# Expert result rows packed by expert counts and scattered by Pool's indirect DMAs, in a two-layer hybrid MoE kernel

## What was changed

The experts' result rows lie one after another in `ysd`, packed by the counts of the 16 experts (4096 rows in all). Each tile of 128 result rows is scattered by an indirect DMA of Pool with a list `yrow`; rows past an expert's count get an index out of bounds and are skipped. A spare expert's rows go to the places after its expert's 384. The zeroing is gone, the last tile's store is no longer in two halves, and SP issues only ring loads. Pool stores the tiles of expert n-1 after the row gathers (and direct weights) of n+2 and before a spare's weights. VectorE works out the lists from prefix sums of the counts.

```diff
@@ -23,7 +23,7 @@
-NROW = 16 * XROWS + 128 * (NSP + 1)
+NROW = 2 * S_LEN
...
-NZY = -(-(NROW - NE * CAP) // 512)
+SKIP = float(2 * NROW)
...
-            V.memset(zt[:], 0.0).then_inc(*dv_init.up('zt'))
...
-        def sp_zero(n):
-            j = NE * CAP // 128 + n * 4
-            k = min(4, NROW // 128 - j)
-            if n == 0:
-                Y.wait_ge(*dv_init.at('zt'))
-            Y.wait_ge(*pe_conv.at(2 + n, 0))
-            Y.dma_start(out=ysd[j * 128:(j + k) * 128, :].rearrange("(p a) (q d) -> p (a q) d", p=128, d=512),
-                        in_=zt[:].unsqueeze(1).to_broadcast([128, 2 * k, 512])).then_inc(*d_zy.up(n))
-
         def sp_B(l):
-            if l == 0:
-                for n in range(NZY):
-                    sp_zero(n)
             sp_rows(l, 0)
...
             sp_load_w(l, 2)
-            for n, e in enumerate(seq):
-                for a in range(tiles_of[e]) if e < NE else ():
-                    i = ysr.slot(l, e, a)
-                    halves = 2 if e == NE - 1 else 1
-                    Y.wait_ge(*dv_ys.at(l, e, a))
-                    for q in range(halves):
-                        if q == halves - 1:
-                            Y.wait_ge(*act_ys.at(l, e, a))
-                        w = D // halves
-                        Y.dma_start(out=ysd[e * CAP + a * 128:e * CAP + (a + 1) * 128, q * w:(q + 1) * w],
-                                    in_=ysb[:, i, q * w:(q + 1) * w]).then_inc(*d_y[i].up(*((l, e, a, 'half') if q < halves - 1 else y_key(l, e, a))))
-                    ysr.done((l, e, a), d_y[i])
-                if n + NBR < NEX:
-                    sp_load_w(l, n + NBR)
+            for n in range(NBR, NEX):
+                sp_load_w(l, n)
 
         last_row = G.to_reg(S_LEN - 1)
+        last_y = G.to_reg(NROW - 1)
         last_own, last_w16 = G.to_reg(ND * 768 - 1), G.to_reg((NE - ND) * 768 - 1)
 
...
         def pool_spare_y(l, e):
-            if e == NE and l == 0:
-                G.wait_ge(*d_zy.at(NZY - 1))
             i = ysr.slot(l, e, 0)
             G.wait_ge(*dv_ys.at(l, e, 0))
             G.wait_ge(*act_ys.at(l, e, 0))
             G.indirect_dma_start(ysd, bass.IndirectOffsetOnAxis(ov0[:, 1, e - NE:e - NE + 1], 0), ysb[:, i, :],
-                                 None).then_inc(*d_yo[e - NE].up(l))
+                                 None, bounds_check=last_y, oob_is_err=False).then_inc(*d_yo[e - NE].up(l))
             ysr.done((l, e, 0), d_yo[e - NE])
+
+        def pool_store_y(l, e):
+            if e >= NE:
+                pool_spare_y(l, e)
+                return
+            for a in range(tiles_of[e]):
+                i = ysr.slot(l, e, a)
+                G.wait_ge(*dv_ys.at(l, e, a))
+                G.wait_ge(*act_ys.at(l, e, a))
+                G.indirect_dma_start(ysd, bass.IndirectOffsetOnAxis(yrow[:, a, e:e + 1], 0), ysb[:, i, :],
+                                     None, bounds_check=last_y, oob_is_err=False).then_inc(*d_y[i].up(*y_key(l, e, a)))
+                ysr.done((l, e, a), d_y[i])
 
         def pool_B(l):
             if l == 1:
@@ -938,10 +923,11 @@
                     pool_load_x(l, n + 2)
                     if n and direct(l, seq[n + 2]):
                         pool_own_w(l, seq[n + 2])
-                    if seq[n + 2] >= NE:
-                        pool_spare_w(l, seq[n + 2])
-                if n and seq[n - 1] >= NE:
-                    pool_spare_y(l, seq[n - 1])
+                if n:
+                    pool_store_y(l, seq[n - 1])
+                if n + 2 < NEX and seq[n + 2] >= NE:
+                    pool_spare_w(l, seq[n + 2])
+            pool_store_y(l, seq[NEX - 1])
             G.wait_ge(*pe_dn.at(l, seq[NEX - 3], tiles_of[seq[NEX - 3]] - 1, 1))
             for c in range(NC8):
                 G.dma_start(out=wpg[:, c, :], in_=w_pg[l].rearrange("(c p) n -> p c n", p=128)[:, c, :]).then_inc(*d_wc.up())
...
-            if l == 0:
-                A.wait_ge(*d_zy.at(NZY - 1))
...
+            V.tensor_tensor_scan(out=inc[:], data0=ones16[:], data1=n16[:], initial=0.0, op0=ALU.mult,
+                                 op1=ALU.add).then_inc(*r.up())
+            V.wait_ge(*r.now())
+            V.tensor_tensor(out=off[:], in0=inc[:], in1=n16[:], op=ALU.subtract).then_inc(*r.up())
+            V.tensor_tensor(out=unused[:], in0=rowid[:].unsqueeze(2).to_broadcast([128, 4, 16]),
+                            in1=n16[:].unsqueeze(1).to_broadcast([128, 4, 16]), op=ALU.is_ge).then_inc(*r.up())
+            V.wait_ge(*r.now())
+            V.scalar_tensor_tensor(out=unused[:], in0=unused[:], scalar=SKIP, in1=rowid[:].unsqueeze(2).to_broadcast([128, 4, 16]),
+                                   op0=ALU.mult, op1=ALU.add).then_inc(*r.up())
+            V.wait_ge(*r.now())
+            V.tensor_tensor(out=unused[:], in0=unused[:], in1=off[:].unsqueeze(1).to_broadcast([128, 4, 16]),
+                            op=ALU.add).then_inc(*r.up())
+            V.wait_ge(*r.now())
+            V.tensor_copy(out=yrow[:], in_=unused[:]).then_inc(*r.up(l, 'yrow'))
 
 
         def dv_ids(l):
             r = dv_rt
+            t3 = tmp[:].rearrange("p t g e -> p t (g e)")
             for k in range(2):
-                V.tensor_tensor(out=Xe[:, k], in0=A12[:, k], in1=eid.unsqueeze(1).to_broadcast([128, 16, 16]),
+                V.tensor_tensor(out=t3, in0=A12[:, k], in1=off[:].unsqueeze(1).to_broadcast([128, 16, 16]),
                                 op=ALU.mult).then_inc(*r.up())
-            V.wait_ge(*r.now())
-            for k in range(2):
-                V.tensor_reduce(out=se2[:, k], in_=Xe[:, k], axis=AX.X, op=ALU.add).then_inc(*r.up())
-            V.tensor_scalar(out=ok2[:], in0=sf[:], scalar1=float(CAP), scalar2=None, op0=ALU.is_gt).then_inc(*r.up())
-            V.wait_ge(*r.now())
-            V.tensor_scalar(out=ov2[:], in0=se2[:], scalar1=float(128 - CAP), scalar2=float((NE - 1) * CAP), op0=ALU.mult,
-                            op1=ALU.add).then_inc(*r.up())
-            V.wait_ge(*r.now())
-            V.tensor_tensor(out=ov2[:], in0=ov2[:], in1=ok2[:], op=ALU.mult).then_inc(*r.up())
-            V.wait_ge(*r.now())
-            V.tensor_scalar(out=ok2[:], in0=sf[:], scalar1=float(XROWS), scalar2=None, op0=ALU.is_le).then_inc(*r.up())
-            V.wait_ge(*r.now())
+                V.wait_ge(*r.now())
+                V.tensor_reduce(out=se2[:, k], in_=t3, axis=AX.X, op=ALU.add).then_inc(*r.up())
+                V.wait_ge(*r.now())
 
         def dv_slots(l):
             r = dv_rt
-            V.scalar_tensor_tensor(out=sf[:], in0=se2[:], scalar=float(CAP), in1=sf[:], op0=ALU.mult, op1=ALU.add).then_inc(*r.up())
-            V.wait_ge(*r.now())
-            V.tensor_scalar(out=sf[:], in0=sf[:], scalar1=dump1[:], scalar2=None, op0=ALU.subtract).then_inc(*r.up())
-            V.wait_ge(*r.now())
-            V.tensor_tensor(out=sf[:], in0=sf[:], in1=ov2[:], op=ALU.add).then_inc(*r.up())
-            V.wait_ge(*r.now())
-            V.tensor_tensor(out=sf[:], in0=sf[:], in1=ok2[:], op=ALU.mult).then_inc(*r.up())
-            V.wait_ge(*r.now())
-            V.tensor_scalar(out=sf[:], in0=sf[:], scalar1=dump[:], scalar2=0.0, op0=ALU.add, op1=ALU.max).then_inc(*r.up())
-            V.wait_ge(*r.now())
-            V.tensor_scalar(out=sf[:], in0=sf[:], scalar1=float(NROW - 1), scalar2=None, op0=ALU.min).then_inc(*r.up())
+            V.scalar_tensor_tensor(out=sf[:], in0=sf[:], scalar=-1.0, in1=se2[:], op0=ALU.add, op1=ALU.add).then_inc(*r.up())
             V.wait_ge(*r.now())
             V.tensor_copy(out=slots[:].rearrange("p i k -> p k i"), in_=sf[:]).then_inc(*r.up(l, 'slots'))
 
...
             V.tensor_scalar(out=va[:], in0=ov[:, 1, :], scalar1=pid, scalar2=None, op0=ALU.is_gt).then_inc(*r.up())
-            V.tensor_scalar(out=rw[:], in0=ov[:, 0, :], scalar1=128.0, scalar2=float(NE * CAP), op0=ALU.mult,
-                            op1=ALU.add).then_inc(*r.up())
-            V.wait_ge(*r.now())
-            V.tensor_scalar(out=rw[:], in0=rw[:], scalar1=pid, scalar2=None, op0=ALU.add).then_inc(*r.up())
+            V.tensor_scalar(out=rw[:], in0=ov[:, 2, :], scalar1=pid, scalar2=None, op0=ALU.add).then_inc(*r.up())
             V.wait_ge(*r.now())
             V.tensor_tensor(out=rw[:], in0=rw[:], in1=va[:], op=ALU.mult).then_inc(*r.up())
             V.wait_ge(*r.now())
-            V.tensor_scalar(out=va[:], in0=va[:], scalar1=-1.0, scalar2=1.0, op0=ALU.mult, op1=ALU.add).then_inc(*r.up())
-            V.tensor_scalar(out=odump[:], in0=ovi, scalar1=float(NSP), scalar2=128.0, op0=ALU.min, op1=ALU.mult).then_inc(*r.up())
-            V.wait_ge(*r.now())
-            V.tensor_scalar(out=odump[:], in0=odump[:], scalar1=dump[:], scalar2=None, op0=ALU.add).then_inc(*r.up())
-            V.wait_ge(*r.now())
-            V.tensor_tensor(out=va[:], in0=va[:], in1=odump[:], op=ALU.mult).then_inc(*r.up())
```

(30 more changed lines are left out.)

## What the kernel has to compute

```python
def hier_moe(xn, ...):                       # xn: rms_norm(h), T = 2048 tokens per core, D = 1024
    ...
    weights = g_w * e_w                      # (T,2): top-1 of 4 groups, top-2 of its 4 experts
    expert_id = g_idx * EXPERTS_PER_GROUP + e_idx
    combine = jnp.sum(one_hot(expert_id, 16) * weights[..., None], axis=1)
    for e in range(16):                      # expert width 512
        hdn = jax.nn.silu(xf @ w_gate[e]) * (xf @ w_up[e])
        y = y + combine[:, e:e + 1] * (hdn @ w_down[e])

for i in range(2):
    h = h + (conformer_conv if i == 0 else moba_attention)(rms_norm(h, g_mix[i]), ...)
    h = h + hier_moe(rms_norm(h, g_ffn[i]), ...)
    h = h + jax.nn.sigmoid(rms_norm(h, g_ple[i]) @ ple_w_gate[i]) * (p[i] @ ple_w_proj[i])
```

## Where the time went without the edit

| what | us |
|---|---|
| median of 3 runs (2017.38 to 2022.1) | 2019.13 |
| the profiled execution, own time | 2019.82 |
| its span (core 3, the slowest) | 2018.8 |
| PE busy | 1685.4 |
| DVE busy / ACT busy / POOL busy | 957.9 / 814.3 / 439.6 |
| layer 0 expert stage, about | 460 to 820 |
| layer 1 expert stage, about | 1553 to 1870 |

### Its profile

One profiled execution on the slowest core, in us unless ns is written; L12 is line 12 of the kernel. 1 busy time (PEld: TensorE's weight loads), 2 busy tenths in 40 slices (PEclk: granted clock), 3 DMA queues, 4 the chain that ended last, 5 costly groups with the idle time before them and its releaser, 6 DMA issues.

```text
span 2018.8 us, 35387 instructions; the slowest of 8 cores (1997.2 to 2018.8 us)
## 1 busy us (share of the span) xinstructions
PE 1685.4 (83%) x11754; PEld 948.5 (47%) x11754; DVE 957.9 (47%) x1776; ACT 814.3 (40%) x1350; POOL 439.6 (22%) x469
## 2 busy tenths in 40 slices
PE   5897857867989769588889999999894999998688
PEld 1343312334545436454346666666442555554643
DVE  3586845662433213266754454453355343322375
ACT  2331246432212112156657777776232222222163
POOL 0002023313211332444300100000002111231455
PEclk9898969987999879799889999999997999999799
DMA  8999999888999999838999999999017699999742
GB/s 163 175 112 112 138 129 128 198 178 213 259 266 272 222 237 268 266 125 112 114 118 113 129 119 116 115 113 127 7 42 239 210 311 308 293 323 271 245 150 110
DMA packets 90435, 360.66 MB, mean 179 GB/s; under 512 B 13523, under 2 KB 14163, under 8 KB 67968
## 3 DMA queue, kind: packets, MB, share of 16 engines
q0 software_dynamic: 45120, 190.25, 59.2%
q1 hardware_dynamic: 44544, 166.88, 25.6%
q10 hardware_dynamic: 576, 1.05, 0.2%
HBM read 421.66 MB, written 160.96 MB: 289 GB/s over the span
## 4 chain that ended last, share of the span: by engine, by line
PE 65%; DMA 10%; DVE 8%; issue 7%; ACT 7%; POOL 1%; SPq 1%; DVEq 0%; ACTq 0%; another core or an unknown queue 0%; POOLq 0%
PE ps L1104 15%; PE ps L1117 7%; PE ps L2172 5%; DMA ysd<-ysb 5%; PE ps L593 4%; PE ps L1935 4%; PE ps L1892 3%; PE ps L610 3%; PE ps L2291 3%; PE ps L2238 2%; PE ps L2268 2%; PE ps L2196 2%; PE ps L1084 2%; DMA h<-xT 2%; PE ps L2243 2%
## 5 line engine op out<-in xcount | busy, mean ns | idle before, releaser
L1104 PE MATMUL ps<-xTT,ring 128*128 128x384 bf16 (+1 forms) x2304 | 374.0, 325 | 42.0 <-DMA ring<-w_moe,ov 14.7
L1104 PEld LDWEIGHTS ps<-xTT,ring 128*128 128x128 bf16 x2304 | 222.9, 102 | 192.3 <-issue 63.0
L2342 ACT ACTIVATE pt<-ps,cst_s 128x512 bf16<-128x512 f32 (+1 forms) x352 | 196.1, 587 | 82.3 <-PE ps L2243 48.7
L1576 DVE TENSOR_TENSOR hdn<-ps,sgs 128x384 bf16<-128x384 f32 (+1 forms) x144 | 75.1, 527 | 270.9 <-PE ps L1104 218.7
L1117 PE MATMUL ps<-ring,hdn 128*128 128x512 bf16 x800 | 179.7, 381 | 4.2 <-DVE hdn L1576 4.2
L1216 ACT ACTIVATE sgs<-ps 128x384 f32<-128x384 f32 (+1 forms) x144 | 66.4, 468 | 234.4 <-PE ps L1104 185.6
L523 POOL DMA_DIRECT2D w<-w_moe x78 | 40.5, 521 | 508.2 <-PE ps L2243 205.7
L1935 PE MATMUL ps<-xgC,wpg 128*128 128x512 bf16 x512 | 125.4, 389 | 15.8 <-DVE xgC L2012 14.0
L1587 DVE COPY ysb<-ps 128x512 f32<-128x512 f32 x100 | 69.2, 692 | 143.1 <-DMA ysd<-ysb 56.3
L1226 ACT COPY ysb<-ps 128x512 f32<-128x512 f32 x100 | 58.6, 586 | 193.9 <-PE ps L1117 107.4
L593 PE MATMUL ps<-xgA,w 128*128 128x512 bf16 x512 | 122.7, 395 | 8.9 <-DVE xgA L502 6.5
(11 more groups left out here) (272 smaller groups left out, 2707.7 us busy)
## 6 DMA issues: line engine op xcount, KB each, us to landing
w<-w_moe POOLq DMA_DIRECT2D x78, 1024.0 KB, 31.9
ring<-w SPq DMA_DIRECT2D x78, 1024.0 KB
ysd<-ysb SPq DMA_DIRECT2D x90, 512.0 KB
ring<-w_moe POOLq DMA_DIRECT2D x18, 1024.0 KB, 27.6
ysd<-zt SPq DMA_DIRECT2D x4, 2048.0 KB, 127.4
xr<-xrow SPq DMA_DIRECT2D x32, 256.0 KB, 2.8
yT<-h SPq DMA_DIRECT2D x32, 256.0 KB
h<-xT SPq DMA_DIRECT2D x28, 256.0 KB, 13.8
```

What stands on the lines that cost most here:

```text
L1104: mm = T.matmul(PS[b][:, 0:n], lhsT=wsl(l, e, j, k, hc * 128, 128), rhs=xTT[:, m % 2, k, 0:n], start=k == 0, stop=k == NC8 - 1)
L1576: V.tensor_tensor(out=hdn[:, mi % 2, hc, 0:n], in0=PS[psr.slot('gu', l, e, hc, 1)][:, 0:n], in1=sgs[:, sgsr.slot(l, e, hc), 0:n], op=ALU.m ...
L2342: ex = A.activation(out=pt_[:, s, a:z], in_=PS[psr.slot('s', hh, i)][:, a:z], func=AF.Exp, bias=cst[:, CO['ab'] + hh * 17 + d:CO['ab'] + h ...
```

## Timing with the edit

The edit cost 2.9% of the run time.

The change makes the kernel slower: 2075.76 us (median of 4 runs, 2070.02 to 2081.7) against 2018.26 us (median of 4 runs, 2010.33 to 2022.1), a ratio of 1.0288 with a 95% interval of 1.0249 to 1.0327. The profiled execution took 2070.02 us; its slowest core is core 6, with a span of 2069.0 us. In the profile of before the slowest was core 3, and core 6 took 2011.5 us. The ratios in this document leave out runs in which some of the cores ran at a lower clock, while the medians given beside them do not, so the ratio is the measure.

What follows compares the result with a forecast made beforehand. The prediction took TensorE to be held up by memory traffic in the first expert stage and by its own work in the second. 2019 + 0 + 5 + 40 + 2 = 2066, less some 11, gave 2055 us, range 2020 to 2085.

Steps and rivals of the forecast that it cites:

- The tail: At each expert stage's end, loads issued behind the last store delay the first gather 20 us per layer, 40 us in all.
- The stores behind direct weights: Layer 0's three long store waits keep their cause on Pool's queue: between -20 and +20 us, likeliest nothing.
- fewer bytes against a stricter order: In layer 0's three store waits, a third fewer result bytes offsets Pool's in-order queue: likeliest nothing.
- Stores behind spare experts' weights: In Pool's queue, a store caught behind a spare expert's weight gathers costs perhaps 5 us.
- Zeroing: The stores of zeros are on no wait of layer 0's chain, so removing them gains nothing.
- List arithmetic: DVE's added work on counts, some ten short operations, costs 2 us.
- Given back later: The later, denser gathers of results give back some 11 us.
- The rival: Layer 0's store waits, freed from ring loads, shrink two thirds, 52 us; tail costs 25: 1992 us; faster 0.14.

## Afterwards

### Why the prediction was right on the direction and wrong on the parts

**Main cause.** The stores moved into Pool's DMA queue, where weights and loads stand ahead of what is needed first. With the stores alone on Pool, as plain copies, the kernel took 2082.34 us (ratio 1.0291), as slow as with the whole change (1.0288). With two orders in that queue turned round and nothing else, result tiles stored ahead of the directly loaded weights, and the gate, projection and pT loads issued before the stores of the last two experts, the ratio was 0.9973 (0.9938 to 1.0007). The cost is neither bytes nor the scatter: the bytes fell by 28.8 MB and the DMA engines' busy share in a stretch of layer 0's expert stage from 97% to 74%, while the waits grew.

**The tail, forecast at 40 us: right mechanism, too large.** The step was that the gate, projection and pT loads come behind the last store and the first gather of results behind them, 20 us in each layer. The mean gap between the last down product and the first routing product grew from 15.9 to 29.7 us in layer 0 and from 18.3 to 30.2 us in layer 1, 25.7 us together. The size, 20 us for each layer, came from landing times of 17.0 and 30.0 us in the kernel before, where these loads run beside ring loads and stores. With the expert stage over, gate weights land in 8.7 us and pT in 18.1 us, as core 6 of the kernel after shows:

```profile
wpg<-w_pg POOLq DMA_DIRECT2D x16, 256.0 KB, 8.7
ptb<-pT POOLq DMA_DIRECT2D x4, 512.0 KB, 18.1
```

Issued early again, these loads gave back the gaps (14.5 and 14.9 us) and brought the ratio to 1.0131, about half of the loss.

**The stores behind direct weights, forecast at nothing: this step failed.** The prediction let "fewer bytes against a stricter order" cancel. Layer 0's expert stage grew by 19.6 us (343.1 to 362.7 us), and these waits are the larger part of it. The reasoning was that the three stores next to a direct load wait anyway, as three long waits on the slowest core's chain before seemed to say. But the first of those starts at 555.22 us, 30 us behind the weights (525.29 us), and only the other two start within 1 us of weights. Core 6 before shows the first two of the three loads, and behind each of them the copies of results that waited longest for a buffer (start, length, operation, idle before and what ended it):

```profile
517.74 1.69 POOL L874 DMA_DIRECT2D ring<-w_moe  x3 [1.39 <-PE ps L1117]
...
568.50 1.68 POOL L874 DMA_DIRECT2D ring<-w_moe  x3 [1.40 <-PE ps L1117]
```

```profile
534.45 0.69 DVE L1587 COPY ysb<-ps 128x512 f32<-128x512 f32 x1 [2.13 <-DMA ysd<-ysb]
...
593.98 0.69 DVE L1587 COPY ysb<-ps 128x512 f32<-128x512 f32 x1 [13.49 <-DMA ysd<-ysb]
601.91 0.69 DVE L1587 COPY ysb<-ps 128x512 f32<-128x512 f32 x1 [7.23 <-DMA ysd<-ysb]
```

In the kernel after, the first load (521.32 us) is followed by this:

```profile
552.09 0.69 DVE L1558 COPY ysb<-ps 128x512 f32<-128x512 f32 x1 [18.79 <-DMA ysd<-ysb,r_yrow]
```

Summed over the 45 us behind each of the three loads, VectorE's waits for a store before such copies had these means over the 8 cores: 3.8, 22.1 and 12.3 us before, 20.0, 21.1 and 11.6 us after. So two of the three waits were there before and kept their size, as the forecast had it. The first load cost almost nothing before (0 to 12.6 us by core) and a full wait after (16.4 to 22.9 us). These 16 us are near the 19.6 us of the stage, though such a wait is not its price one for one. With the tiles stored ahead of the weights the three means were 11.5, 12.3 and 0 us, 28.9 us less in all, and the stage took 346.3 us, 16.4 us less (346.2 us together with the early loads). Why the first load cost so little before, with a tile of SP issued as close to it as at the second, no run separates. That fewer bytes would help was half of the failed step. The kernel that stored all the old rows from Pool had the same ratio (1.0291 with an interval of 1.0222 to 1.0360, against 1.0288), so a gain is not shown, and one below some 14 us is not excluded.

**Stores behind spare experts' weights, forecast at 5 us.** On core 6 the chain after has a wait of 20.77 us for such a store in layer 0 and one of 24.79 us in layer 1, but a wait on a chain is not its price. VectorE's waits for stores in layer 0's experts outside the 45 us behind the direct loads grew from a mean of 18.5 to 39.5 us, and were still 40.1 us with both orders turned round, where no net loss was left. Layer 0's experts took 19.6 us and layer 1's 4.3 us longer after than before; with the spare weights left out of both kernels it was 12.9 and 0.9 us. That is some 10 us in all that go with them, each figure from one profiled execution. Yet with both orders turned round and the spare weights in place the two stages were only 3.1 and 3.6 us longer than before. So this term has no firm size of its own.

**Zeroing, forecast at nothing: no gain seen.** The first expert starts at a mean of 463.1 us, 461.9 us before, and the kernel that stores from Pool and keeps the zeroing is no slower by the ratio than the one without it. On a single core the zeroing can come onto the path: in the kernel before without spare weights, SP's issue of it stands in core 0's chain with 19.51, 74.60 and 71.64 us, and that core reached its first expert at 478.2 us, 12 us behind the mean of 466.2 us.

**List arithmetic, forecast at 2 us**, cannot be seen: VectorE is busy 957.2 us against 957.9 us. **Given back later, forecast at 11 us**, came to 5.3 us.

**The rival** (stores freed from the ring loads, the waits of layer 0 down by two thirds) did not occur: the stores left the queue of the ring loads, but went into the queue that carries the direct weights, and their waits behind the three direct loads grew from a mean of 38.2 us (3.8, 22.1 and 12.3) to 52.7 us (20.0, 21.1 and 11.6).

So the sum missed in two terms of opposite sign (40 for 25.7, 0 for 19.6), and the slowest core lost more than the mean, 57.5 us against 45.5 us. That the time of 2075.76 us lies in the range of 2020 to 2085 us is in part luck: the range was 65 us wide, and the two errors cancelled in part.

On the queue, the Trainium skill, in "DMA: Bandwidth & Descriptors", section "SWDGE vs HWDGE vs iDMA", states that only one queue is allocated for the DMAs that GpSimd issues, and that each DMA engine goes round between that queue and the others'. The effect of the order within Pool's queue agrees: with the tiles ahead of the direct weights layer 0's experts took 346.3 us and not 362.7 us. But a queue of its own did not free a store from the weights. A tile issued 2 us behind 3 MB of weights in Pool's queue held its buffer for 28.60 us, and before, one issued from SP's queue 1.5 us ahead of such weights held it for 34.77 us. The same page, section "Two DMAs through the same engine are not ordered", says that descriptors in one queue of one DMA engine start in order but are pipelined; no run here shows single descriptors, only that twelve gathers ahead of the loads closed the gap and the next two, behind them, were then waited for 25.91 us.

### What to carry to other kernels

When a transfer moves to another engine, write down the new queue's order and ask of each small urgent transfer what large one is now ahead of it; move the large one to where it has time, and do not just push it behind the next few. Price a load by its landing time in the stage where it will run. What fewer bytes save can be lost in a stage that waits for order, and a busy share that falls while waits grow is the sign of it. Read a stage over all cores before calling one core's chain its pattern.

### What the runs showed of the hardware

- Removing 28.8 MB of traffic and the zeroing gave no gain that the ratios resolve (1.0288 with the scatter, 1.0291 with plain stores of all rows, each with stores behind weights; a gain below some 14 us is not excluded).
- Scatters of 128 rows with some indices out of bounds kept Pool busy for 1.00 us each, 96.1 us in all. With both orders turned round some 3 us of that lie on the chain of the slowest core in layer 0's experts.
- A store issued within 2 us of 3 MB of weights that are cast on the way held its buffer for about 30 us from either queue: 34.77 us from SP's before, 28.60 us from Pool's after, both on core 6.
- The median landing time of a direct weight piece was 19.2 to 27.6 us by core before, when stores ran beside it from SP's queue, and 16.8 to 19.3 us after, with the stores behind it in Pool's queue. Gate weight pieces landed in 12.2 to 17.0 us before, issued in the expert stage, and in 6.7 to 9.4 us after, issued behind it. The same transfer has no one price.
